# Two orders on VectorE in an attention stage: the copy of turned probabilities between two heads, and the reciprocals ahead of the weight split

**Trace summary.** One profiled execution on the slowest core, in us unless ns is written; L12 is line 12 of the kernel. 1 busy time (PEld: TensorE's weight loads), 2 busy tenths in 40 slices (PEclk: granted clock), 3 DMA queues, 4 the chain that ended last, 5 costly groups with the idle time before them and its releaser, 6 DMA issues. The chain is left out here.

```text
span 2516.4 us, 32763 instructions
## 1 busy us (share of the span) xinstructions
PE 2463.0 (98%) x13233; PEld 2076.7 (83%) x13233; DVE 1515.9 (60%) x2171; ACT 1184.5 (47%) x1504; POOL 423.4 (17%) x463
## 2 busy tenths in 40 slices
PE   9999999999999999999989999999999998999999
PEld 7888878888888888888877888888878877898998
DVE  5556674464445744644666446446766667897644
ACT  5544554454454544544455444444554445444442
POOL 0002310000001100000131000002249702680000
PEclk9999999999999999999999999999999999999999
DMA  8655445556544465555425555555435542345553
GB/s 246 196 188 155 136 145 190 184 175 193 184 152 135 142 193 184 175 191 186 141 93 168 184 185 182 185 185 155 152 131 187 184 151 90 112 131 188 176 192 126
DMA packets 313942, 418.09 MB, mean 166 GB/s; under 512 B 18761, under 2 KB 271042, under 8 KB 313794
## 3 DMA queue, kind: packets, MB, share of 16 engines
q1 hardware_dynamic: 313794, 416.01, 51.5%
HBM read 414.92 MB, written 1.05 MB: 165 GB/s over the span
## 5 line engine op out<-in xcount | busy, mean ns | idle before, releaser
L487 DVE TENSOR_TENSOR wlo<-raw,whi 128x2048 fp32r<-128x2048 f32 (+1 forms) x388 | 902.2, 2330 | 599.4 <-ACT whi L479 598.5
L479 ACT ACTIVATE whi<-raw 128x2048 fp32r<-128x2048 f32 (+1 forms) x393 | 742.1, 1893 | 464.1 <-DMA raw<-in_ffn_w_dram 400.4
L634 PE MATMUL ps<-whi,xh 128*128 128x512 f32 (+4 forms) x1847 | 692.7, 375 | 5.2 <-DVE wlo L1515 2.2
L636 PE MATMUL ps<-whi,xl 128*128 128x512 f32 (+4 forms) x1847 | 685.8, 371 | 0.0
L635 PE MATMUL ps<-wlo,xh 128*128 128x512 f32 (+4 forms) x1847 | 685.4, 371 | 0.0
L634 PEld LDWEIGHTS ps<-whi,xh 128*128 128x128 f32 x1847 | 349.4, 189 | 70.8 <-issue 9.8
L636 PEld LDWEIGHTS ps<-whi,xl 128*128 128x128 f32 x1847 | 349.4, 189 | 60.1
L635 PEld LDWEIGHTS ps<-wlo,xh 128*128 128x128 f32 x1847 | 349.6, 189 | 57.7
L634 PE MATMUL ps<-whi,oh 128*128 128x512 f32 x944 | 380.0, 403 | 0.0
L636 PE MATMUL ps<-whi,ol 128*128 128x512 f32 x944 | 369.1, 391 | 0.0
L635 PE MATMUL ps<-wlo,oh 128*128 128x512 f32 x944 | 367.9, 390 | 0.0
(11 more groups left out here) (357 smaller groups left out, 2721.8 us busy)
## 6 DMA issues: line engine op xcount, KB each, us to landing
raw<-in_ffn_w_dram SPq DMA_DIRECT2D x350, 512.0 KB, 4.8
raw<-in_ffn_w_dram SPq DMA_DIRECT2D x88, 1024.0 KB, 4.9
raw<-in_w_ff_dram SPq DMA_DIRECT2D x32, 1024.0 KB, 5.1
raw<-in_w_out_dram SPq DMA_DIRECT2D x20, 1024.0 KB, 4.9
raw<-in_w_in_dram SPq DMA_DIRECT2D x20, 1024.0 KB, 5.2
raw<-in_dsa_w_in_dram SPq DMA_DIRECT2D x32, 512.0 KB, 4.8
raw<-in_dsa_w_in_dram SPq DMA_DIRECT2D x12, 1024.0 KB, 5.2
raw<-in_fox_w_in_dram SPq DMA_DIRECT2D x16, 512.0 KB, 4.7
```

Source lines behind the costliest of these rows:

```text
L479: act.activation(hi(u)[:, 0:w], raw[:, (slot[u] + 1) % SLOTS, 0:w], ACT.Copy).then_inc(sem("hi_ready"), 1)
L487: dve.tensor_tensor(lo(u)[:, 0:w], raw[:, (slot[u] + 1) % SLOTS, 0:w], hi(u)[:, 0:w].bitcast(F32), ALU.subtract).then_inc(sem("lo_ready"), 1)
L634: pe.matmul(o, ah, bh, start=start, stop=False, skip_group_check=True)
L636: return pe.matmul(o, al, bh, start=False, stop=stop, skip_group_check=True)
```

**Starting point.**

| | us |
|---|---|
| median of 3 runs (lowest to highest) | 2517.39 (2516.45 to 2519.31) |
| the profiled execution: its time, its span in the trace | 2518.46, 2516.4 |
| TensorE busy in the span | 2463.0 (98%) |
| VectorE busy | 1515.9 (60%) |
| ScalarE busy | 1184.5 (47%) |
| GpSimd busy | 423.4 (17%) |

**Reference program.**

```python
def second_block(x, norm_mix, w_in, ...):
    h = rms_norm_2(x, norm_mix[l])
    qa, ka, va, u, qm, km, vm, gates = split_in(h @ w_in[l])
    oa = swa_attention(qa, ka, va, sinks[l], slopes_swa)      # 8 heads, 2 key heads
    ya = oa @ w_o_swa[l]
    ys = s5_ssm(u, ...)                                       # the state-space branch
    ...
    om = moba_attention(qm, km, vm, slopes_moba)              # 8 heads, 2 key heads
    yc = om @ w_o_moba[l]
    ...

def swa_attention(q, k, v, sinks, slopes):
    s = jnp.einsum('bnqhgd,bnkhd->bnhgqk', qb, kb) * ATTN_SCALE
    bias = -slopes * dist
    s = jnp.where(mask, s + bias, -jnp.inf)
    p = jax.nn.softmax(jnp.concatenate([s, sink], axis=-1), axis=-1)[..., :-1]
    o = jnp.einsum('bnhgqk,bnkhd->bnqhgd', p, vb)

def moba_attention(q, k, v, slopes):     # at 256 tokens: causal attention within the one block
    ...
    s_own = jnp.einsum('bhqd,bhkd->bhqk', qi, k_own) * ATTN_SCALE - slopes * dist_own
    s_own = jnp.where(dist_own >= 0, s_own, -jnp.inf)
    p = jax.nn.softmax(logits, axis=-1)
    o = ...
```

**Change tried.** In the column mixer alone (`col`), VectorE's `turned_p` of step i stands between the two `front` calls of the step instead of behind both, and the two `recip` calls of the step stand ahead of `split_lo` instead of behind it. In step 7, which has no `front`, `turned_p` stays where it was. The dropped `mla` in a condition changes nothing, since this loop does not run for that mixer.

```diff
--- before.py
+++ after.py
@@ -1903,9 +1903,15 @@
                                 turned_qk(n)
                         if i + 1 < NP:
                             front(2 * i + 2)
+                            if col:
+                                turned_p(i)
                             front(2 * i + 3)
-                        turned_p(i)
-                        if not (col and i == NP - 2) and (mla or col or i < NP - 3):
+                        if not col or i == NP - 1:
+                            turned_p(i)
+                        if col and i + 1 < NP:
+                            recip(2 * i + 2)
+                            recip(2 * i + 3)
+                        if not (col and i == NP - 2) and (col or i < NP - 3):
                             split_lo(dve, attn_ahead(st, i))
                         if col and i == NP - 1:
                             dve.wait_ge(sem("z_zero"), 1)
@@ -1915,7 +1921,7 @@
                             values(1)
                         if not mla and not col and i % 2 == 0 and q + 1 < NG:
                             values(q + 1)
-                        if i + 1 < NP:
+                        if not col and i + 1 < NP:
                             recip(2 * i + 2)
                             recip(2 * i + 3)
                         low(i)
```

**Estimate beforehand.** TensorE, nearly always busy in the column mixer, was the bound, so only its waits counted. About 2.5 us lost plus perhaps 0.7 us for slower matmuls, carried over in full, gave 2520.6 us, range 2515.5 to 2524.5.

**Effect.** New time over old: 1.0023, so close to no change.

| | before | changed |
|---|---|---|
| median of 14 runs each (lowest to highest), us | 2517.03 (2514.89 to 2519.31) | 2522.65 (2520.12 to 2525.59) |
| ratio to before, 95% interval | | 1.0023 [1.0015, 1.0030] |
| the profiled execution: time, span, us | 2518.46, 2516.4 | 2525.59, 2523.4 |

The kernel became slower by 5.6 us, a little over 0.2%.

What follows compares the result with a forecast made beforehand.

Steps and rivals of the forecast that it cites:

- Step 1: Column mixer: the split goes from 2104.43 to about 2106.8, so TensorE's state-space input comes 2.3 us later.
- Step 1's balance: The state-space input's 2.3 us delay eats 2.2 us of saved waits behind it; about 0.5 us is lost.
- Step 2: Next split waits for exponentials; the copy of turned queries behind it ends 3.3 us later, costing TensorE about 3.3 us.
- The clock: TensorE's matmuls run slower after the new gaps, costing perhaps 0.7 us in all.
- two later waits: TensorE's later waits for VectorE's copy of turned probabilities: they give back 0.6 and 0.9 us.
- step 6: Late in the column mixer: the moved copy of turned probabilities delays the last head by 0.7 us.
- The less likely case: Two new TensorE gaps of 2.3 and 3 us each bring lower granted clock: 2524 us; slower had chance 0.20.

**Why the prediction was right in its mechanism and too small in its sizes.**

**The main cause.** The change made the kernel slower because the reciprocals of the next two heads, which need ScalarE's exponentials, stand ahead of the weight split, which needs only the high part of the weights. With the reciprocals alone moved the kernel took 2524.51 us, 0.27% over before; with the copy alone moved it took 2516.52, not to be told from the 2517.11 of the kernel before beside them; with the whole change it took 2522.65 against 2517.03. In the trace of the changed kernel VectorE has the high part at 2103.6 us and begins the split at 2106.24, right behind the second reciprocal at 2106.15. The Trainium skill says the same of VectorE in "TensorE: Matmul & The Clock Gate", section "Architectural detail: the array is 16× 32×32, not 1× 128×128": its queue is strictly first in, first out. The trace agrees: nothing passed the waiting reciprocal.

**Step 1, right.** (Step i turns and uses the probabilities of pair i of heads and prepares those of pair i+1.) It was foretold that the split would go from 2104.43 to about 2106.8 and the state-space input would come 2.3 us later, since TensorE took that split's tile up the moment it was ready. Measured from the start of the stage the split came 2.7 us later (2106.24 less 2079.27, against 2104.43 less 2080.20), and TensorE waited 2.76 us for it where it had waited 0.18. In step 0 the split came 2.6 us later too (2094.16 and 2092.49 less the same starts), and the next scores came only 0.1 us later, because TensorE came to that tile only at 2096.49, and the split had ended at 2096.43.

**Step 1's balance, wrong.** The forecast was that 2.2 us of saved waits for the probabilities would pay for this up to 0.5 us. The values of step 2 in fact began 2.5 us later (2113.13 less 2079.27, against 2111.53 less 2080.20). One part of the difference is that 0.67 of the 2.2 us stayed: with VectorE's copy out of the way, the values waited for ScalarE's copy of the second head. The larger part is that after the wait of 2.76 us TensorE ran slowly, at 0.50 to 0.53 of its clock from 2108.5 to 2111.3 us: the products of the state-space input took 0.41 us each in place of 0.28, and the block to the next turns 2.7 us (2108.56 to 2111.29) in place of 1.5 (2106.78 to 2108.32). That stretch had been given no price of its own.

**Step 2, right in kind, too small.** The next split again waits for exponentials, and the copy of turned queries stands behind it. The forecast was 3.3 us for the scores of step 3; they came 5.5 us later (2121.10 less 2079.27 against 2116.55 less 2080.20). Three terms make up these 5.5 us. The high part of that split was ready 3.4 us later (2114.78 and 2112.28 less the same starts), because ScalarE's copy of the second head's probabilities, which stands ahead of the high part in its list, waited for turns that came late. The split then began 2.64 us behind the high part and not 0.04, because it waited for the exponentials: 2.6 us, the delay that was foretold. And 0.5 us came back, because the reciprocals no longer stand between the split and the copy of turned queries. The first term is the one that was too small in the forecast, in which step 1 left only 0.5 us.

**The clock, the term that was mis-sized.** The sum held 0.7 us for all slow matmuls. The granted clock (PEclk) by stretches of 5 us (length, busy us and instructions of PE, PEld, DVE, ACT and POOL, PEclk, DMA share, GB/s), in the kernel before:

```profile
2105.00:2110.00 5.00, 4.15 (x38) 3.13 (x38) 4.81 (x16) 2.33 (x11) 2.22 (x4) 1.00 0.65 211
2110.00:2115.00 5.00, 3.47 (x24) 3.24 (x25) 3.92 (x9) 5.00 (x14) 0.00 (x0) 0.72 0.01 2
2115.00:2120.00 5.00, 4.58 (x36) 3.87 (x34) 4.29 (x21) 1.69 (x7) 2.21 (x4) 0.94 0.01 3
2120.00:2125.00 5.00, 4.64 (x45) 4.17 (x46) 3.64 (x19) 1.79 (x7) 1.90 (x4) 1.00 0.00 0
```

And the same stretches in the changed kernel:

```profile
2105.00:2110.00 5.00, 2.24 (x14) 1.84 (x15) 4.22 (x8) 1.52 (x7) 3.91 (x4) 0.86 0.65 211
2110.00:2115.00 5.00, 4.33 (x35) 3.95 (x35) 2.55 (x13) 2.50 (x4) 0.00 (x0) 0.80 0.00 2
2115.00:2120.00 5.00, 1.46 (x13) 1.25 (x11) 3.35 (x7) 2.66 (x11) 3.39 (x4) 0.88 0.00 0
2120.00:2125.00 5.00, 3.90 (x19) 3.28 (x20) 3.50 (x16) 0.74 (x3) 0.52 (x1) 0.50 0.02 3
```

TensorE was busy 1.46 us of the 5 ahead of 2120, and in the 5 behind it had 0.50 of its clock, the 1.2 of its two levels of 1.2 and 2.4 GHz. The scores of step 3, with the turns and the projection behind them, took 5.2 us (2121.10 to 2126.26, where the values begin) in place of 3.2 (2116.55 to 2120.36, less 0.64 of idling): 2.0 us, and 1.2 more in step 2 as told above. So about 3 us of the 6.6 by which the attention stage grew (63.5 to 70.2 us, from VectorE's first copy of turned queries to its first build of the next stage's matrices) are after-effects of the waits on the clock, not the waits. The kernel before had one such stretch as well (0.72 from 2110 to 2115 us), but it cost nothing that shows: the next scores began at 2116.55, and VectorE's copy of the turned queries, without which they can't begin, ended only at 2116.40. The share is read from the rows and not measured; no run here changed the clock by itself.

**The copy, over-rated where it helped.** Of the two later waits that were to be given back, the 0.94 us of step 5 went and stayed in the kernel with the reciprocals alone moved; the 0.64 us of step 3 went in both, since TensorE was late there itself. In step 6 the values lost 0.8 us where 0.7 was foretold. But the largest wait for the copy, 1.57 us in step 2, was not worth having: with the copy alone moved it fell to 0.67 us, and the next scores then waited 2.60 us for VectorE's turned queries, which came at the same distance from the stage's start as before (35.50 and 35.52 us). TensorE's work ahead of those scores was not what set their time. That wait had a slow stretch behind it as well: the scores took 1.65 us in place of 0.93.

**The balance.** The sum itself does not come out: 2.3 us of delay less 2.2 us of saved waits leave 0.1 and not 0.5, and the terms as listed (0.5 and 3.3 lost, 0.6 and 0.9 given back, 0.7 lost in step 6) make 3.0 us and not 2.5, before the 0.7 us for slow matmuls. (The waits that the change was said to aim at are six in the rows, not four; no later number hangs on this.) The forecast was 2520.6 us, called most likely no change within 0.2%, leaning to slower. The kernel took 2522.65, slower by 0.23%, with 0.2% inside the interval of 0.15 to 0.30%. The less likely case, put at 2524 us, was that the two gaps would each have a lower clock behind them, and that is what the rows show: 0.50 to 0.53 behind the first and 0.50 behind the second. The time lies inside the range because the range reached up to that case; the loss forecast by the sum was 3.2 us, and 5.6 were measured.

**What to carry to other kernels.**

Ahead of an instruction that waits for another engine, put the long job whose input is already there: an early place in an in-order list is early only if the operands are. Before moving a wait, look for what stands behind it on the same engine and who takes that up the moment it ends; here a row of 0.18 us of waiting for the low weights told that every delay of the split would reach TensorE in full. And a new gap on TensorE has a second price: behind those of 2.8 and 4.6 us here, the matmuls ran at about half the clock and cost another 1.2 and 2.0 us by the rows.

**What the runs showed of the hardware that was not expected.**

The second head's reciprocal was not earlier at all (26.9 us behind the stage's start in both kernels), and its probabilities came 1 us later, although GpSimd began the first of its two scalings 0.25 us after that reciprocal began (2106.40 and 2106.15). That scaling ran beside the split of 2.27 us and took 2.37 us, where the same operation takes 0.40 (0.72 at this place before). The rows of GpSimd in the kernel before (two scalings for the first head of step 2, two for the second):

```profile
2107.08 0.40 POOL L889 TENSOR_TENSOR pr<-pr,rs 128x128 f32<-128x128 f32 x1 [10.04 <-DVE rs L1806]
2107.44 0.61 POOL L890 TENSOR_TENSOR pr<-pr,rs 128x256 f32<-128x256 f32 x1
2108.01 0.72 POOL L889 TENSOR_TENSOR pr<-pr,rs 128x128 f32<-128x128 f32 x1
2108.69 0.61 POOL L890 TENSOR_TENSOR pr<-pr,rs 128x256 f32<-128x256 f32 x1
```

And in the changed kernel:

```profile
2105.13 0.40 POOL L889 TENSOR_TENSOR pr<-pr,rs 128x128 f32<-128x128 f32 x1 [7.86 <-DVE rs L1806]
2105.49 0.61 POOL L890 TENSOR_TENSOR pr<-pr,rs 128x256 f32<-128x256 f32 x1
2106.40 2.37 POOL L889 TENSOR_TENSOR pr<-pr,rs 128x128 f32<-128x128 f32 x1 [0.29 <-DVE rs L1806]
2108.73 0.61 POOL L890 TENSOR_TENSOR pr<-pr,rs 128x256 f32<-128x256 f32 x1
```

The same 2.37 us stands at the other two splits of the changed kernel (2094.32 and 2117.58). Where the reciprocals were put back behind the split it is gone: in step 1 alone it was 0.71 us there, in step 2 alone 0.40, and still 2.37 at the other splits. The Trainium skill's "SBUF — State Buffer", section "Who interferes with whom", says that a VectorE instruction with two inputs in SBUF, as the split is, contends with a GpSimd instruction that reads SBUF, and that the pair of ports which the two engines share is an exclusive lock. The trace agrees: the scaling began 0.16 us after the split and ended at 2108.77, 0.26 us behind it. It was not on the path here, since TensorE turned these probabilities only at 2111.29, but it means that here the reciprocals placed right ahead of a split delivered the second head's probabilities behind it all the same.
